# An encoder block on eight cores: unread products between the first transposes, GLU weights by chunk, and the conv's weights made behind the first GLU chunk

**Trace summary.** The page is one execution under the profiler, slowest core; times in us unless marked ns, Lnnn a source line. Parts: engine busy times, 40 slices in busy tenths (PEclk is TensorE's granted clock), DMA queues, the critical chain, the costliest instruction groups (busy, mean ns, idle before and its releaser), DMA issues.

```text
span 709.9 us, 11019 instructions; the slowest of 8 cores (702.9 to 709.9 us)
## 1 busy us (share of the span) xinstructions
PE 681.6 (96%) x3632; PEld 317.5 (45%) x3696; DVE 308.5 (43%) x371; ACT 183.3 (26%) x301; POOL 96.2 (14%) x216
## 2 busy tenths in 40 slices
PE   4998999999999999999999999999999999999995
PEld 1543544543544544444444444444444444444442
DVE  2477266265464254523323233233333333356535
ACT  4442553553353341111111111111111111123213
POOL 2322233233202310100100000100010000011102
PEclk9999999999999999999999999999999999999998
DMA  8988994397179754391640000730016300022212
GB/s 193 180 209 148 139 230 78 81 164 120 47 126 151 102 82 84 85 160 37 92 87 0 1 1 0 119 60 1 0 18 103 60 0 1 1 90 90 118 60 118
DMA packets 52184, 61.00 MB, mean 86 GB/s; under 512 B 32002, under 2 KB 42370, under 8 KB 51108
## 3 DMA queue, kind: packets, MB, share of 16 engines
q1 hardware_dynamic: 46340, 36.45, 22.7%
q0 software_dynamic: 5648, 23.60, 21.1%
q10 hardware_dynamic: 144, 0.26, 0.1%
HBM read 66.03 MB, written 10.52 MB: 108 GB/s over the span
## 4 chain that ended last, share of the span: by engine, by line
PE 77%; DMA 14%; issue 2%; SPq 2%; DVE 2%; ACT 1%; POOL 1%; POOLq 0%; DVEq 0%; ACTq 0%
PE psall L591 43%; PE psall L604 19%; DMA h_scratch<-arena 4%; PE psall L573 4%; PE psall L529 4%; DMA arena<-arena 4%; PE psall L471 2%; PE psall L619 2%; DMA arena<-w_in 2%; DMA arena<-x 2%; DMA arena<-h_scratch 2%; SPq L253 1%; PE psall L544 1%; PE psall L516 1%; DMA arena<-bsb 1%
## 5 line engine op out<-in xcount | busy, mean ns | idle before, releaser
L591 PE MATMUL psall<-arena 128*128 128x512 bf16 x1379 | 314.3, 379 | 2.6 <-DMA arena<-w_up 0.7
L591 PEld LDWEIGHTS psall<-arena 128*128 128x128 bf16 x1408 | 137.5, 98 | 167.2 <-issue 2.0
L604 PE MATMUL psall<-arena 128*128 128x512 bf16 x627 | 148.5, 379 | 0.7
L983 DVE TENSOR_TENSOR arena<-arena,psall 128x512 bf16<-128x512 f32 x88 | 60.5, 688 | 191.5 <-PE psall L591 183.6
L812 ACT ACTIVATE arena<-psall 128x512 f32<-128x512 f32 x88 | 52.2, 595 | 315.9 <-PE psall L591 315.9
L989 DVE TENSOR_TENSOR arena<-arena,psall 128x1024 f32<-128x1024 f32 x72 | 88.0, 1222 | 84.1 <-PE psall L604 84.1
L604 PEld LDWEIGHTS psall<-arena 128*128 128x128 bf16 x640 | 62.5, 98 | 75.8 <-issue 0.5
L729 ACT ACTIVATE arena<-arena 128x1024 bf16<-128x1024 f32 (+2 forms) x50 | 52.0, 1040 | 104.1 <-DVE arena L975 43.6
L332 POOL TENSOR_SCALAR arena<-arena 128x1 f32<-128x1 f32 (+1 forms) x80 | 23.8, 298 | 274.4 <-ACT arena L729 206.5
L471 PE MATMUL psall<-arena 128*128 128x512 bf16 x248 | 56.1, 379 | 0.4
L573 PE MATMUL psall<-arena 128*128 128x512 bf16 x251 | 55.6, 379 | 0.3
(11 more groups left out here) (72 smaller groups left out, 316.5 us busy)
## 6 DMA issues: line engine op xcount, KB each, us to landing
arena<-h_scratch SPq DMA_DIRECT2D x32, 270.0 KB, 8.3
arena<-x SPq DMA_DIRECT2D x16, 512.0 KB, 10.2
y<-arena SPq DMA_DIRECT2D x15, 512.0 KB, 2.6
arena<-w_gate POOLq DMA_DIRECT2D x9, 512.0 KB, 8.5
arena<-w_up POOLq DMA_DIRECT2D x9, 512.0 KB, 12.6
arena<-w_in POOLq DMA_DIRECT2D x3, 1024.0 KB, 18.5
arena<-w_down POOLq DMA_DIRECT2D x3, 1024.0 KB, 8.8
arena<-w_down POOLq DMA_DIRECT2D x2, 1280.0 KB, 19.6
```

Source lines behind the costliest of these rows:

```text
L591: ins = pe.matmul(bank(bk), lhsT=wt[:, 1024 * c + 128 * dc:1024 * c + 128 * dc + 128], rhs=hnT[g][:, dc, :], start=(dc == 0), stop=(dc == 7))
L604: ins = pe.matmul(bank(bk + hf), lhsT=actT[ui % 2][:, c, 128 * j:128 * j + 128], rhs=wdb[p % 2][:, 1024 * c + 512 * hf:1024 * c + 512 * hf ...
L983: dve.tensor_tensor(out=actT[ui % 2][:, c, :], in0=sl[m % 2], in1=bank(PU_BANKS[m % 2]), op=ALU.mult).then_inc(s["v_act"], 1)
```

**Timings so far.**

| what | value |
|---|---|
| time, median of 3 runs (lowest to highest) | 710.69 us (709.75 to 712.76) |
| profiled execution: its own time / span of its slowest core | 711.45 us / 709.9 us |
| spans of the eight cores | 702.9 to 709.9 us, granted clock 0.994 to 0.998 |
| TensorE (PE) busy | 681.6 us, 96% of the span |
| VectorE (DVE) / ScalarE (ACT) / GpSimd (POOL) busy | 308.5 / 183.3 / 96.2 us |
| 0 to 13 us: PE busy, DMA share | 6.75 us, 0.76 |
| 13 to 25 us: PE busy, DMA share | 8.94 us, 1.03 |
| 45 to 55 us: PE busy, DVE busy | 9.62 us, 8.92 us |
| 55 to 65 us: PE busy, DMA share | 9.80 us, 1.00 |
| 65 to 80 us: PE busy (of 15 us), granted clock | 12.56 us, 0.89 |
| 200 to 690 us: PE busy (of 490 us) | 486.21 us |
| 690 to 710 us: PE busy (of 20 us) | 11.91 us |

**Task.**

```python
def reference(x, ...):                       # x: (2, 8192, 1024) f32
    xn = rms_norm(x, norm1_g)
    z = einsum('bsd,de->bse', xn, w_in)      # 1024 -> 2048: u 512, v 512, a 512, g 512
    u, v = split(gelu(z[..., :1024]), 2)
    v = layer_norm(v, gmlp_ln_g, gmlp_ln_b)
    y_a = u * (masked w_s (128 x 128 a head, 4 heads) applied to each 128-token block of v + b_s)
    a, g = split(z[..., 1024:], 2)
    h = a * sigmoid(g)                       # the GLU, 512 channels
    h = causal depthwise conv of 31 taps over h + conv_b
    y_b = silu(layer_norm(h, conv_ln_g, conv_ln_b))
    h = x + concat([y_a, y_b]) @ w_out
    n = rms_norm(h, norm2_g)
    h = h + (silu(n @ w_gate) * (n @ w_up)) @ w_down    # hidden width 2816
    return rms_norm(h, final_norm_g)
```

**Change tried.** The first products and the order of the first group are rearranged. Between the first transposes TensorE issues 26 products of the identity into a bank that nothing reads (`keep_warm`). The third tile is transposed ahead of the first v products. The spatial bias row is broadcast, and copied by ScalarE, after the first transposes instead of before. The GLU's weights come in four pieces of 512 KB (as bf16), one for each chunk, instead of two of 1 MB, laid out by chunk in HBM; the SyncE queue's x loads wait for the second piece. The halo's GLU products move from before the third chunk to before the fourth. On VectorE the copy of the first norm's row moves ahead of the second tile, and `cw` is made right after the first GLU chunk instead of after the first group's gating. Tiles 6 and 7 get buffers of their own for their normalised form, the first `load_hs` goes ahead of tile 7's transpose, and the x loads of group 2 go ahead of group 1's stores. At the end, the last tile's root is taken by ScalarE and inverted by VectorE in place of GpSimd's power, and VectorE alone applies it.

```diff
--- before.py
+++ after.py
@@ -155,6 +157,7 @@
         ones = uT[1][:, 0:128]
         g1row = place(o_out, [128, D], F32)
         bsrow = place(o_out + 4096, [128, 512], F32)
+        xs67 = [place(o_out + 4096 + 2048 * i, [128, D], BF16) for i in range(2)]
         sigh = place(o_out + 8192, [128, 128], F32)
         hsth = place(o_out + 8704, [128, 128], BF16)
         hst2 = cn[2:4]
@@ -187,9 +192,15 @@
         def tile_of(t):
             return t if t < 4 else t + 1

+        def scaled(n):
+
+            return xs67[n - tile_of(6)] if n in (tile_of(6), tile_of(7)) else xs[n % 2]
+
         def dma_T(n):

-            return s[f"d_T{n % 2}"], 16 * ((n - HALO_N - 1) // 2 + 1)
+            if n in (tile_of(6), tile_of(7)):
+                return s[f"d_T{n - 1}"], 16
+            return s[f"d_T{n % 2}"], 16 * ((n - HALO_N - 1) // 2 + (1 if n < tile_of(6) else 0))

         def glu_of(g, k):
             return 4 * g + k
@@ -283,9 +294,12 @@
             store_h(0, 3)
             transpose_tile(tile_of(5))
             transpose_tile(tile_of(6))
+            load_hs(0, 0)
             transpose_tile(tile_of(7))
-            load_hs(0, 0)
             load_hs(0, 1)
+            for k in range(4):
+                sp.wait_ge(s["a_sq1"], tile_of(4 + k) + 1)
+                load_x(8 + k)
             for g in range(1, NG):
                 if g == NG - 1:
                     sp.wait_ge(s["v_xs"], NT + 1)
@@ -295,7 +309,7 @@
                     transpose_tile(1 + NT)
                     transpose_tile(1 + NT + 1)
                 store_h(g, 1)
-                if g < NG - 1:
+                if g == 2:
                     for k in range(4):
                         sp.wait_ge(s["a_sq1"], tile_of(4 * g + k) + 1)
                         load_x(4 * g + 4 + k)
...
+            load_win(8192, 10240, "d_wv0")
             x_rsqrt(0)
-            load_win(0, 2048, 4096, "d_wv1")
+            load_win(10240, 12288, "d_wv1")
             x_rsqrt(1)
-            load_win(1, 0, 4096, "d_wb0")
+            load_win(0, 2048, "d_wb0")
             x_rsqrt(2)
-            load_win(2, 0, 4096, "d_wb1")
+            load_win(2048, 4096, "d_wb1")
             x_rsqrt(3)
-            load_win(3, 0, 4096, "d_wu")
             x_rsqrt(4)
+            load_win(4096, 6144, "d_wb2")
+            load_win(6144, 8192, "d_wb3")
+            load_win(12288, 16384, "d_wu")
             for i in range(NG):
                 for j in range(4):
                     v_rsqrt(4 * i + j)
@@ -463,12 +467,12 @@

             def z_b(g, k):
                 m = glu_of(g, k)
-                pe.wait_ge(s[f"d_wb{k // 2}"], 16)
+                pe.wait_ge(s[f"d_wb{k}"], 16)
                 bg, ba = ZB_BANKS[k]
-                for b, c0 in ((bg, 256 + 128 * (k % 2)), (ba, 128 * (k % 2))):
+                for b, c0 in ((bg, 128), (ba, 0)):
                     wait_bank(b)
                     for dc in range(8):
-                        ins = pe.matmul(bank(b), lhsT=win[:, 1 + k // 2, dc, c0:c0 + 128], rhs=xsT[g % 2][:, dc, :],
+                        ins = pe.matmul(bank(b), lhsT=win_b[:, k, dc, c0:c0 + 128], rhs=xsT[g % 2][:, dc, :],
                                         start=(dc == 0), stop=(dc == 7))
                     ins.then_inc(s["p_zb"], 1)
                     held[b] = (s["v_glu"], m + 1)
...
                 pe.wait_ge(s["a_T"], HALO_N + 1)
-                pe.wait_ge(s["d_wb0"], 16)
-                pe.wait_ge(s["d_wb1"], 16)
                 for k in range(4):
-                    for b, c0 in ((6, 256 + 128 * (k % 2)), (7, 128 * (k % 2))):
+                    pe.wait_ge(s[f"d_wb{k}"], 16)
+                    for b, c0 in ((6, 128), (7, 0)):
                         for dc in range(8):
-                            ins = pe.matmul(bank(b)[:, HALO * k:HALO * k + HALO], lhsT=win[:, 1 + k // 2, dc, c0:c0 + 128],
+                            ins = pe.matmul(bank(b)[:, HALO * k:HALO * k + HALO], lhsT=win_b[:, k, dc, c0:c0 + 128],
                                             rhs=xsTh[:, dc, :], start=(dc == 0), stop=(dc == 7))
                 ins.then_inc(s["p_zh"], 1)
                 held[6] = held[7] = (s["v_gluh"], 1)
@@ -631,10 +634,11 @@
                 ins = pe.matmul(bank(4 + hf), lhsT=ones[0:1, :], rhs=g1row[0:1, 512 * hf:512 * hf + 512], start=True, stop=True)
             ins.then_inc(s["p_g"], 1)
             held[4] = held[5] = (s["v_grow"], 1)
-
-            pe.wait_ge(s["d_bs"], 16)
-            pe.matmul(bank(6), lhsT=ones[0:1, :], rhs=bsrow[0:1, :], start=True, stop=True).then_inc(s["p_bs"], 1)
-            held[6] = (s["a_bs"], 1)
+            def keep_warm(n):
+
+                for _ in range(n):
+                    pe.matmul(bank(7), lhsT=identb, rhs=identb.unsqueeze(1).broadcast_to([128, 4, 128]), start=True, stop=True)
+
             pe.wait_ge(s["v_small"], 1)

             def z_v_half(j, hf):
...
+            keep_warm(5)
             transposes(0, 0)
+
+            pe.wait_ge(s["d_bs"], 16)
+            pe.matmul(bank(6), lhsT=ones[0:1, :], rhs=bsrow[0:1, :], start=True, stop=True).then_inc(s["p_bs"], 1)
+            held[6] = (s["a_bs"], 1)
+            keep_warm(9)
             transposes(1, 1)
+            keep_warm(8)
+            transposes(2, 0)
+            keep_warm(4)
             z_v_half(0, 0)
-            transposes(2, 0)
             z_v_half(1, 0)
             transposes(3, 1)
             z_v_half(2, 0)
@@ -667,9 +679,8 @@
                 g = i - 1
                 if i == 0:
                     for k in range(4):
-                        if k == 2:
+                        if k == 3:
                             z_halo()
-                        if k == 3:

                             pe.wait_ge(s["v_ones"], 1)
                             pe.wait_ge(s["v_wst"], 2)
@@ -815,12 +826,12 @@
             act.activation(out=junk[:, 0:128], in_=ones, func=AF.Square, scale=1.0 / 32.0).then_inc(s["a_warm"], 1)
             last_square.append((s["a_warm"], 1))
             x_square(0)
-            act.wait_ge(s["p_bs"], 1)
-            act.copy(out=bsb, in_=bank(6).rearrange("p (h i) -> p h i", h=4)).then_inc(s["a_bs"], 1)
             x_square(1)
             evacuate(0, 0)
             x_square(2)
             evacuate(1, 1)
+            act.wait_ge(s["p_bs"], 1)
+            act.copy(out=bsb, in_=bank(6).rearrange("p (h i) -> p h i", h=4)).then_inc(s["a_bs"], 1)
             x_square(3)
             evacuate(2, 0)
             act.wait_ge(s["d_xh"], 16)
@@ -884,12 +895,15 @@
                     if c < 4 and NU - 5 <= ui - 1 < NU - 2:
                         y_square(4 * (ui - 1 - NU + 5) + c)
             for j in range(4):
+                if j == 2:
+                    act.wait_ge(s["a_sq3"], 1)
+                    act.activation(out=std, in_=ss3[:, 0:1], func=AF.Sqrt, scale=1.0).then_inc(s["a_std"], 1)
                 y_square(NT - 4 + j)
-            act.wait_ge(s["v_og"], 1)
-            act.wait_ge(s["g_r3"], NT)
-            act.activation(out=ot[3][:, 512:1024], in_=ot[3][:, 512:1024], func=AF.Identity,
-                           scale=r3[:, NT - 1:NT]).then_inc(s["a_oh"], 1)
-            act.wait_ge(s["a_oh"], 1)
+            act.wait_ge(s["a_lh"], 1)
+            act.wait_ge(s["v_eps"], 1)
+            act.wait_ge(s["a_std"], 1)
+            act.activation(out=std, in_=ss3h, func=AF.Sqrt, scale=1.0, bias=ss3e).then_inc(s["a_std"], 1)
+            act.wait_ge(s["v_out"], NT + 1)
             act.dma_start(out=y_v[:, NT - 1, 512:1024], in_=ot[3][:, 512:1024]).then_inc(s["d_yh"], 16)
@@ -905,17 +919,17 @@
                 dve.wait_ge(s["v_small"], small[0])

             def scale_xs(n, src, rr, npart=128, row=grow):
-                if n - 2 > HALO_N:
-                    dve.wait_ge(*dma_T(n - 2))
-                elif n >= 2:
+                if n - 2 > HALO_N + 2:
+                    dve.wait_ge(*dma_T(n - 4 if n - 2 <= tile_of(7) else n - 2))
+                elif 2 <= n <= HALO_N + 2:
                     dve.wait_ge(s["p_T"], n - 1)
-                dve.scalar_tensor_tensor(out=xs[n % 2][0:npart, :], in0=src, scalar=rr, in1=row[0:npart, :], op0=ALU.mult,
+                dve.scalar_tensor_tensor(out=scaled(n)[0:npart, :], in0=src, scalar=rr, in1=row[0:npart, :], op0=ALU.mult,
                                          op1=ALU.mult).then_inc(s["v_xs"], 1)

             def xs_tile(t):
                 n = tile_of(t)
                 dve.wait_ge(s["g_r1"], n + 1)
-                scale_xs(n, xres[:, t, :], r1[:, n:n + 1], row=bank(4, 1024) if t < 2 else grow)
+                scale_xs(n, xres[:, t, :], r1[:, n:n + 1], row=bank(4, 1024) if t == 0 else grow)

             def hn_tile(t):
                 dve.wait_ge(s["g_r2"], t + 1)
...

             def output_last():
-
                 t = NT - 1
-                dve.wait_ge(s["d_y3"], 16 * (t // 4))
+                dve.wait_ge(s["a_sq3"], NT)
```

(87 more changed lines are left out.)

**After the run.** The edit cost 0.92% of the run time.

The changed kernel took 716.92 us (median of 4 runs, 716.58 to 759.27) against 710.37 us before, a ratio of 1.0092 with a 95% interval of 1.0078 to 1.0106: slower by 6.5 us. The profiled execution took 716.9 us, and its slowest core, core 4, spans 714.9 us.

A forecast was written before the change was run, and what follows sets the result against it. The prediction took TensorE to bound the kernel nearly everywhere, so only its waits could yield time. Conv 4.07 - 1.0 for tile 7's transpose + 0.6 at the end = 3.7 us, giving 707.0 us, 8 in 10 between 703.5 and 711.5 us.

The forecast's parts named there:

- The start: First group: v products at the faster pace, first GLU chunk some 3 us sooner; not expected to reach the end.
- The conv: Conv's second half: an earlier reload of the GLU output removes 2.39 us of wait and 1.68 us of slowness, 4.07 us.
- The charge: Group 1: tile 7's transpose falls behind the first reload in the queue, counted as a loss of 1 us.
- The conv's weights: First group: taking their 4.42 us off VectorE helps the next statistics but is by itself no wait of TensorE's.
- The end: Last store's path: GpSimd's 1.30 us power gives way to a root and a reciprocal, a gain of 0.6 us.
- The other side: Group 0's gating idles TensorE, its clock falls, group 1's v products slow, tile 7 late: some 8 us lost, 714 us; slower 0.12.

**Why the prediction was wrong.**

The main cause of the 6.5 us is the halo's move from before the third GLU chunk to before the fourth. It puts the tanh of the halo's gate, on ScalarE, behind the squares of x tiles 4 and 5, the second of which waits for its load until about 43 us; TensorE's next product needs the bank that this gating frees. On all eight cores TensorE waited 3.7 to 5.8 us there, where it had waited for nothing, and the product behind took 2.04 instead of 1.02 us (granted clock 0.50 on the core read). With this move alone, in the kernel before, the kernel took 715.56 us, a ratio of 1.0088 (1.0072 to 1.0104) against 1.0092 for the whole change; with the tanh alone put ahead of the two squares, the changed kernel came back to 712.68 us, a ratio of 1.0033.

- **The start.** The prediction said that the first group gains some 3 us and that this does not reach the end, because the x tiles of group 1 come when they came before and TensorE waits for them. This step failed. It treated the start as a gain that is lost later, and put the halo's new place at nothing without a reason: it followed the x loads through ScalarE's squares to VectorE's tiles, and not to the halo's tanh, which now stands behind those squares on ScalarE. The load did set the pace, and it came about when it came before (the second square began at 43.42 instead of 42.97 us), but it acted through ScalarE's order, ahead of the gating that the prediction looked at: the first spatial product began 7 us later, not 3 us earlier and waiting. Nor was there a gain of 3 us to lose: the unread products took 9.8 us of TensorE, the first eight v products behind them ran at 0.24 instead of 0.47 us but began 3.3 us later on the slowest core, and the first GLU chunk began at 27.6 instead of 28.0 us in the median over the cores.
- **The conv.** The prediction counted 4.07 us there, by an earlier reload, less 1 us for tile 7's transpose behind it. The mechanism was right, and both sizes were off. The conv ran without a wait, on the slowest core 7.09 instead of 11.35 us, a gain of 4.26 us; but that slowest core was the only one whose conv had gone on at the slower pace before, and in the median over the cores the conv, to its transposes, fell from 8.9 to 7.0 us, a gain of 1.9 us. The charge was too small: on the slowest core the v products of group 1 waited 3.67 us for tile 7 and went on at the lower clock, so that they took 12.2 instead of 7.07 us, a loss of 5.2 us; in the median it is 13.3 instead of 10.6 us from these products to the conv, a loss of 2.7 us. The charge missed that the transpose lands behind 1 MB of reload (6.7 to 8.8 us after its issue, 2.7 to 2.9 us with the reload put back behind it) and that the clock can fall after the wait, as it did on three cores. With the reload put back behind tile 7, the conv waited again and the kernel took 1.0083 (1.0061 to 1.0104) of the time before, against 1.0092 (1.0078 to 1.0106): no measurable difference.
- **The conv's weights.** That they help no wait of TensorE by being moved was right. Not seen was that their new place can hurt: with the tanh moved ahead of the squares, TensorE's wait for the gating is still 1.43 us on every core, and VectorE's chain behind these 4.42 us ends it, 0.64 us after the tanh.
- **The end.** 0.6 us was counted for the root on ScalarE. From the last product to the last store's issue it was 0.5 us on the slowest cores, to the span's end 1.1 us in the median over the cores: the mechanism was right, the size somewhat low.
- **The other side.** The clause of the slower case (714 us) named a fallen clock and a late tile 7, both of which came. It put TensorE's idle time into the gating of group 0, not before the row-sum of the spatial weights ahead of it, had all 32 v products of group 1 slowed where it was the last eight on three cores, and gave the case too little weight (0.12).

What stays open: the time without the unread products, for which there is no ratio; four of its cores show the same wait and spans as the changed kernel's. The rest of the change, with the halo back before the third chunk, VectorE's first group in its old order and the first reload behind tile 7, measured 709.33 us, a ratio of 0.9988 (0.9974 to 1.0003); this leaves room for its 1.1 us at the end (0.15%) and does not tell it from noise. VectorE's new order was not undone by itself.

**What to carry to other kernels.**

When work is moved on one engine, read what stands ahead of it on every other engine that has a hand in it: a small operation (here a tanh of 0.26 us) behind one that waits for a load inherits the whole wait, and hands it to whoever needs the bank. Work that frees a bank wants other work of TensorE between it and the next user; here the third chunk's products, 3.4 us, had covered the tanh and the gating. On one DMA queue, moving one transfer ahead of another moves the wait with it; count both users, each with the slower clock after its wait.

**What the runs showed of the hardware.**

On the slowest core the clock came back lower after waits of 4.0 and 3.7 us: the granted clock was 0.50 in the 1.9 us after the one and 0.56 in the 3.0 us after the other, while in the 4.0 and 5.4 us before such waits it was 1.00. With TensorE busy it rose to 0.84 in the next 4.1 us and 1.00 in the 8.2 us behind. The Trainium skill, "TensorE: Matmul & The Clock Gate", section "What's actually happening", says that the throttled clock is the default and that activity releases it; the trace agrees as to the release. Of the default no row here tells: the view of the granted clock says 1.00 from the start of both kernels, though the products there ran at half their later pace.

Less expected was that one wait did both. With the tanh ahead of the squares, TensorE waited 1.43 us for the gating on every core of one execution: on core 0 the granted clock was then 0.65 and the row-sum took 1.56 us, on two more cores 1.56 and 1.63 us, on the other five 1.10 us, and on cores 2 and 6 of these the granted clock stayed at 1.00. In the changed kernel, core 6 went on at 1.00 even after a wait of 2.93 us for tile 7. The length of the last wait alone does not tell what clock follows; what else does, no run here shows.

At the start of the changed kernel, nine unread products took 4.02 us (0.45 us each), the eight after them 2.41 us (0.30 us each) and the last four 1.03 us (0.26 us each); TensorE had been busy for most of the time since 6 us. The 26 took 9.8 us. Behind them the 32 v products took 1.89 + 2.75 + 2.76 = 7.40 us, against 1.86 + 1.91 + 3.04 + 2.76 = 9.57 us on the slowest core of the kernel before (one of the 32 is missing in its trace): the faster pace gave back about 2 us.
